# Four edits to an eight-core layer kernel: summed decays in a scan, a convolution tap on another engine, a moved weight queue and deeper row buffers

## The chip, the cores and the metric

One Trainium2 chip, eight cores; each core computes one of the eight batch entries of the same layer, and no data passes between cores. The metric is the device time in microseconds of the slowest core. A profile is one execution, on its slowest core. Engines: PE is TensorE, DVE VectorE, ACT ScalarE, POOL GpSimd, SP SyncE, which only issues DMAs here.

## The reference

A token sequence of 4096 (plus 256 of context), width 1024, in float32. Cut to what matters:

```python
sh1, sc1, g1, sh2, sc2, g2 = split(silu(c) @ w_mod + b_mod, 6)          # modulation, w_mod is 1024 x 6144
prj = modulate(rmsnorm(x), sh1, sc1) @ w_in                             # z, xbc, dt, f
xbc = silu(depthwise_conv(xbc, conv_w) + conv_b)                        # 5 taps, 2048 channels
# scan over chunks of 128 tokens, forward and backward, 4 groups of 4 heads
cb = einsum('bclgn,bcsgn->bcgls', cm, bm)                               # C B of a group, the same for both directions
y_diag = einsum('bcgrls,bcsgrp->bclgrp', cb[:, :, :, None] * exp(seg), xd)
y_off = einsum('bcqgn,bcgrpn->bcqgrp', cm, h_in) * exp(a_cs)[..., None]
y = y_f + flip(y_b) + d_skip * xs;  y = rmsnorm(y * silu(z)) * norm_w
x = x + g1 * (concat([y, fourier_mixer(f)]) @ w_out)
# experts: 32, two of them for each token; rows sorted by expert, blocks of 128 rows
y_rows = (silu(xb @ w_eg[e]) * (xb @ w_eu[e])) @ w_ed[e]
x = x + g2 * segment_sum(y_rows * row_gate);  out = rmsnorm(x) * final_norm
```

## The kernel before

Every engine runs one program, written out by hand: the stages pre, conv, four, scan, out, route, expert and final in this order, each with one function per engine (`pre_pe`, `conv_act`, ...), and a barrier of all engines between stages. Inside a stage an engine executes its instructions strictly in order, and `wait_ge(semaphore, n)` holds all that stand behind it.

**pre** (preamble). For 34 tiles of 128 tokens: `load_x` on SP into one of NXT buffers `xt`, square sum and scaling on ACT (L432, L443), eight transposes on PE (L503), a multiply on DVE (L552) into `utmp`, an addition on POOL (L572) into `uT`. The 12 modulation blocks of 512 columns (`mod_block`, L452 for the first four, L457 for the others) read `wm`, two buffers of 2 MB, filled by `load_wm` on SP; a reload waits for `s_mm`, the block that frees its buffer. Blocks 0 to 3 come ahead of the tiles, blocks 4 to 11 after tiles 2, 5, ... 23 (`BLK_AFTER`); DVE copies each of them out (L557) behind its tile's multiply. The last ten tiles also fold Fourier weights (`fold`), for which `wff` is loaded over `wm[0]`.

**conv.** For 16 chunks cc of 128 channels: nine projections on PE over tokens (L655), evicted by ACT into `pre[cc % 2]` in bfloat16 (L705), five taps on DVE over 4356 positions into `acc[cc % 2]` in float32 (L768 the first, a plain scaling; L771 the other four), then Silu on ACT (L739, L740) into `post`. PE transposes `post` of chunk cc (`turn`) between its projections 2 to 6 of chunk cc+2, and ACT copies the result to `tokb` (L713), which SP stores. So ACT's order is Silu(cc), then the nine evictions of cc+2 with the five copies of cc between them, then Silu(cc+1). PE has four PSUM banks for projections. POOL loads `wcb` and casts expert weights through DRAM beside all this (`cast_weights`).

**scan.** First a backward pass of states, then a loop over 32 chunks j and 4 groups g, 128 units u = 4j + g. PE's order in unit u is `seg(u+1)` (two pairs of matmuls L1140, L1142, one for each direction, exponents into three banks), `off(u)` (L1165, L1166), for g = 0 `cb(j+1)` (L1151), for g = 1 `state` (L1086), and `diag(u)` (L1176). ACT turns the exponents to decays in `eb`, float32, 512 columns for each direction (L1268). DVE's order in unit u is the multiply of both directions by C B into `mt` (L1337, 1024 elements), then `scale_off(u)`, which multiplies what `off(u)` left in PSUM (L1326), and for g = 0 `decay` (L1287). POOL multiplies for the states and sums `tmp` into `yout` (L1019, L1025, L1028); SP loads the backward states `hbr`, three chunks ahead, and every fourth chunk the operands (`load`). `diag(u)` multiplies `mt` with the tokens, for each of four heads once per direction, summed in PSUM.

**out** and **route**: output projection, residual, router; then a list of 96 blocks of 128 rows, sorted by expert. The route stage builds one-hot tiles `rowoh` and `tokoh`, and at its end POOL gathers the first weights and the first NH blocks' rows.

**expert.** Block t (of 96) uses weight buffer t % 4 of `Wgu` (2 MB) and `Wd` (1 MB); a gather is skipped by its index when the buffer's expert stays. PE's order is `gate_up(t)` (L1847), `turn_rows(t+1)` (L1836), `down(t-1)` (L1866), `turn_act(t)`. POOL's order for t: wait until `gate_up(t-4)` is done, gather `Wgu` for t, gather rows of t into `hsblk[t % NH]` (L1794), gather `Wd` for t-1. All these gathers go through one queue.

**final**: two gathers of expert results for each tile, sum, norm, store.

## Time and profile before

| | us |
|---|---|
| median of 3 runs (3072.19 to 3179.57) | 3075.72 |
| profiled execution | 3059.41 |
| its span on the slowest core (cores: 3010.3 to 3057.9) | 3057.9 |
| PE busy | 2149.8 (70%) |
| DVE busy | 1486.5 (49%) |
| ACT busy | 1160.6 (38%) |
| POOL busy | 1105.6 (36%) |

The span is the time from the first to the last instruction of the core shown. Busy time is an average over stages that have different limits, so it doesn't tell what ends last in any of them. The stages of the profiled core, read from the barriers: pre to 272 us, conv to 679, four to 898, scan to 1578 (its loop of 128 units from 1102), out to 2030, route to 2108, expert to 2848, final to the end.

### The profile page before, as it was taken

The page shows a single profiled execution, that of the slowest core. Times are in us where ns is not written, and L with a number is a line of the kernel's source. Part 1 is how long each engine was busy: PE and PEld are TensorE (multiplying, and loading weights), DVE is VectorE, ACT ScalarE, POOL GpSimd, SP SyncE. Part 2 cuts the span into 40 slices and gives each one's busy share as a digit, 9 for nine tenths or more (in the row PEclk, how much of TensorE's full clock was granted, in tenths as well). Part 3 has the DMA queues.
Part 4 walks back from the last instruction along what each step waited for, and adds up shares of the span by engine and source line. Part 5 has one row for each costly group of instructions (what it writes and reads, how often), then busy time and mean ns, then how long its engine had stood idle before and what let it go on. Part 6 is the DMA issues. An engine that isn't in the chain of part 4 may idle for free.

```text
span 3057.9 us, 38321 instructions; the slowest of 8 cores (3010.3 to 3057.9 us)
## 1 busy us (share of the span) xinstructions
PE 2149.8 (70%) x11457; PEld 1077.5 (35%) x11650; DVE 1486.5 (49%) x1672; ACT 1160.6 (38%) x1869; POOL 1105.6 (36%) x746
## 2 busy tenths in 40 slices
PE   5466888727964476899968999935788879769100
PEld 1224444413332332334324555522344434335000
DVE  1124999982123245777744444473233323223456
ACT  2333565521013354666646767711222222112122
POOL 1223000000014344656646777721343434324331
PEclk9778999968987655555559999966899999889655
DMA  8445588929837768675695666517999999995798
GB/s 243 164 164 124 108 167 166 183 78 149 206 106 159 179 167 164 163 169 138 152 198 174 199 199 200 170 62 176 258 259 250 255 267 263 234 240 171 256 327 330
DMA packets 237051, 583.85 MB, mean 191 GB/s; under 512 B 33452, under 2 KB 132268, under 8 KB 216376
## 3 DMA queue, kind: packets, MB, share of 16 engines
q0 software_dynamic: 65744, 245.52, 39.9%
q1 hardware_dynamic: 171112, 335.87, 33.3%
q8 instruction: 105, 1.72, 0.2%
q14 instruction: 90, 0.74, 0.1%
HBM read 796.03 MB, written 221.51 MB: 333 GB/s over the span
## 4 chain that ended last, share of the span: by engine, by line
PE 34%; DMA 29%; DVE 17%; issue 7%; ACT 6%; POOL 5%; SPq 2%; DVEq 0%; ACTq 0%; POOLq 0%; another core or an unknown queue 0%
DMA sb_hsblk<-h_s,sb_tokidx 11%; PE ps_bank L1847 7%; DVE sb_acc L771 6%; DMA out<-sb_of 5%; PE ps_bank L1866 4%; DMA hb_s<-sb_hw 4%; PE ps_bank L1140 3%; PE ps_bank L1142 3%; PE ps_bank L457 2%; DVE sb_mt L1337 2%; POOL sb_x1t L1451 2%; PE ps_bank L836 2%; PE ps_bank L655 2%; DMA sb_xt<-x 2%; PE ps_bank L838 2%
## 5 line engine op out<-in xcount | busy, mean ns | idle before, releaser
L1847 PE MATMUL ps_bank<-sb_Wgu,sb_hTx 128*128 128x512 bf16 x1504 | 349.9, 382 | 4.3 <-ACT sb_hTx L1885 1.3
L771 DVE SCALAR_TENSOR_TENSOR sb_acc<-sb_pre,sb_cpar,sb_acc 128x4356 f32<-128x4356 bf16 x64 | 304.3, 4755 | 7.1 <-DVE sb_acc L771 0.5
L655 PE MATMUL ps_bank<-sb_uT,sb_wcb 128*128 128x512 bf16 (+1 forms) x1122 | 258.0, 385 | 13.2 <-ACT sb_pre L705 7.1
L1337 DVE TENSOR_TENSOR sb_mt<-sb_eb,sb_cbf 128x1024 bf16<-128x1024 f32 x128 | 231.0, 1805 | 13.4 <-ACT sb_eb L1268 13.4
L1866 PE MATMUL ps_bank<-sb_Wd,sb_actT 128*128 128x512 bf16 x736 | 203.7, 426 | 4.1 <-DVE sb_yblk L1912 1.4
L1847 PEld LDWEIGHTS ps_bank<-sb_Wgu,sb_hTx 128*128 128x128 bf16 x1536 | 147.0, 99 | 168.7 <-issue 12.1
L1788 POOL DMA_INDIRECT sb_Wgu<-wgu,sb_widx x96 | 95.4, 993 | 293.7 <-PE ps_bank L1836 183.4
L1921 DVE TENSOR_TENSOR sb_actb<-ps_bank,sb_sgb 128x512 bf16<-128x512 f32 x96 | 66.4, 692 | 277.8 <-ACT sb_sgb L1892 177.6
L1019 POOL TENSOR_TENSOR sb_xdd<-sb_xq,sb_dts 128x1024 bf16<-128x1024 bf16 x66 | 142.1, 2163 | 133.7 <-DMA sb_bq<-tok_s 91.2
L1912 DVE TENSOR_TENSOR sb_yblk<-ps_bank,sb_g 128x512 f32<-128x512 f32 x192 | 123.7, 686 | 120.2 <-PE ps_bank L1866 93.7
L1268 ACT ACTIVATE sb_eb<-ps_bank 128x512 f32<-128x512 f32 x256 | 149.7, 600 | 76.3 <-PE ps_bank L1142 75.5
L1025 POOL TENSOR_TENSOR sb_tmp<-sb_tmp 128x1024 f32<-128x1024 f32 x32 | 101.3, 3164 | 186.1 <-ACT sb_yout L1227 173.0
L1140 PE MATMUL ps_bank<-sb_rh,sb_lh 32*128 32x512 bf16 x256 | 151.9, 593 | 15.0 <-issue 7.6
L1836 PE MATMUL ps_bank<-sb_ident_b,sb_hsblk 128*128 128x128 bf16 x768 | 66.4, 237 | 135.0 <-DMA sb_hsblk<-h_s,sb_tokidx 134.4
L655 PEld LDWEIGHTS ps_bank<-sb_uT,sb_wcb 128*128 128x128 bf16 x1152 | 114.8, 102 | 129.9 <-issue 30.3
L1788 POOL DMA_INDIRECT sb_Wd<-w_ed,sb_widx x96 | 95.0, 989 | 177.0 <-PE ps_bank L1866 151.3
L1885 ACT COPY sb_hTx<-ps_bank 128x512 bf16<-128x512 bf16 x96 | 56.2, 585 | 267.4 <-PE ps_bank L1836 255.9
L1086 PE MATMUL ps_bank<-sb_xdd,sb_bq 128*128 128x256 bf16 x264 | 65.9, 380 | 120.6 <-DVE ps_bank L1287 94.8
L1326 DVE TENSOR_TENSOR sb_tmp<-ps_bank,sb_ea 128x512 f32<-128x512 f32 x128 | 88.1, 689 | 121.5 <-PE ps_bank L1166 121.5
L572 POOL TENSOR_TENSOR sb_uT<-sb_utmp,sb_modT 128x1024 bf16<-128x1024 f32 x34 | 64.6, 1900 | 200.8 <-DVE sb_utmp L552 200.8
L1892 ACT ACTIVATE sb_sgb<-ps_bank 128x512 f32<-128x512 f32 x96 | 57.3, 597 | 205.8 <-DMA sb_xt<-x 99.6
L1287 DVE TENSOR_TENSOR ps_bank<-ps_bank,sb_dts 128x512 f32<-128x512 f32 x128 | 82.8, 692 | 105.8 <-ACT sb_hw L1207 101.8
(261 smaller groups left out, 4385.7 us busy)
## 6 DMA issues: line engine op xcount, KB each, us to landing
y_sorted<-sb_yblk SPq DMA_DIRECT2D x96, 512.0 KB
sb_xt<-x SPq DMA_DIRECT2D x64, 512.0 KB, 5.8
wgu<-w_eg POOLq DMA_DIRECT2D x32, 1024.0 KB, 27.9
wgu<-w_eu POOLq DMA_DIRECT2D x32, 1024.0 KB, 12.7
sb_wm<-w_mod SPq DMA_DIRECT2D x12, 2048.0 KB
sb_tabs<-dft_tab SPq DMA_DIRECT2D x4, 4096.0 KB
sb_xq<-tok_s SPq DMA_DIRECT2D x16, 1024.0 KB, 8.9
y_s<-sb_yout SPq DMA_DIRECT2D x32, 512.0 KB, 5.3
```

What stands on the lines that cost most here:

```text
L655: mm = pe.matmul(psA[g % 4][:, 0:n], lhsT=wb[:, kc, j * 128:(j + 1) * 128], rhs=uT[:, kc, tok0:tok0 + n], start=(kc == 0), stop=(kc == KC ...
L771: dve.scalar_tensor_tensor(out=ab[:, :], in0=pb[:, tap:tap + CL], scalar=cpar[:, cc, tap:tap + 1], in1=ab[:, :], op0=ALU.mult, op1=ALU.add ...
L1019: pool.tensor_tensor(out=s64(xdd[k % 3][:, :]), in0=x64(xq[L % 2], ii), in1=bcast64(dtsv(3 if d == 0 else 5)[:, ORDER[d][n], d, :]), op=AL ...
L1025: pool.tensor_tensor(out=t2[:, 0, :], in0=t2[:, 0, :], in1=t2[:, 1, :], op=ALU.add).then_inc(s_ysum, 1)
L1140: pe.matmul(SEG[v % 3][:, :], lhsT=lh[d][gp, j * 128:(j + 1) * 128], rhs=rh[(j // 4) % 2][d][gp, :, ii * 128:(ii + 1) * 128], start=True, ...
L1142: pe.matmul(SEG[v % 3][:, :], lhsT=ident_b[:, :], rhs=neg[:, d, :, :].rearrange("p r l -> p (r l)"), start=False, stop=True).then_inc(s_se ...
L1268: act.activation(out=eb[u % 2][:, d, :], in_=SEG[v % 3][:, :], func=AF.Exp).then_inc(s_exp, 1)
L1337: dve.tensor_tensor(out=mt[u % 2][:, :, :].rearrange("p d (r l) -> p (d r) l", l=128), in0=eb[u % 2][:, :, :].rearrange("p d (r l) -> p (d ...
L1788: pool.indirect_dma_start(out=wt[t % NSTR][:, :], out_offset=None, in_=src[:, :], in_offset=bass.IndirectOffsetOnAxis(ap=widx[:, b:b + 1], ...
L1847: mm = pe.matmul(dst[:, :], lhsT=hTb[t % 2][:, kc, :], rhs=Wgu[t % NSTR][:, off + kc * 512:off + (kc + 1) * 512], start=(kc == 0), stop=(k ...
L1866: mm = pe.matmul(pd[nb][:, :], lhsT=actT[t % 2][:, fc, :], rhs=Wd[t % NSTR][:, fc * D + nb * 512:fc * D + (nb + 1) * 512], start=(fc == 0) ...
L1912: dve.tensor_tensor(out=yblk[t % NY][:, nb * 512:(nb + 1) * 512], in0=pd[nb][:, :], in1=g12[:, 1, nb * 512:(nb + 1) * 512], op=ALU.mult).t ...
```

## The change

- pre: `load_wm` moves from SP to POOL; blocks 0 to 5 are asked for at the start, the later ones after the POOL addition of the tile that `BLK_AFTER` names. NXT goes from 4 to 7; `csf` and `w4f` are loaded at the start.
- conv: the first tap becomes an ACT instruction, `first_tap(cc)`, behind the nine evictions of its chunk; DVE does four taps.
- scan: DVE adds the decays of both directions (512 elements), does `scale_off(u)`, and then multiplies the sum by C B (512 elements); `diag(u)` has four matmuls in place of eight.
- expert: NH goes from 4 to 8, and the rows of block t + 4 are gathered where those of t were; the one-hot tiles `rowoh` lie at another address.

```diff
-                NXT = 4
+                NXT = 7
...
-                    mt = [sb("mt%d" % i, [128, 2, 512], BF16) for i in range(2)]
+                    mt = [sb("mt%d" % i, [128, 512], BF16) for i in range(2)]
...
-        NH, NY = 4, 4
+        NH, NY = 8, 4
...
-                rowoh = [sb("rowoh%d" % j, [128, NT, 128], F16) for j in range(2)]
+                rowoh = [nc.alloc_sbuf_tensor_at("sb_rowoh%d" % j, [128, NT, 128], F16, offset=dts_at + 8192 * j) for j in range(2)]
...
         def pre_sp(sp):
-            def load_wm(b):
-                if b >= 2:
-                    sp.wait_ge(s_mm, b - 1)
-                sp.dma_start(out=wm[b % 2][:, :, :], in_=w_mod_v[:, :, b * 512:(b + 1) * 512]).then_inc(d_wm[b % 2], 16)
-                sp.dma_start(out=bmr[b % 2][0:1, :], in_=bmod_d[0:1, b * 512:(b + 1) * 512]).then_inc(d_wm[b % 2], 16)
...
-            load_wm(0)
-            load_wm(1)
+            for i in range(4):
+                load_x(i)
             sp.dma_start(out=n2row[:, :], in_=rbig_d[:, 5, :]).then_inc(d_n2, 16)
-            load_x(0)
-            load_x(1)
-            load_wm(2)
-            load_wm(3)
-            load_x(2)
-            load_x(3)
-            load_wm(4)
-            load_wm(5)
+            sp.dma_start(out=csf[:, :], in_=csf_d[:, :]).then_inc(d_fw, 16)
+            sp.dma_start(out=w4f[:, :, :], in_=w_four_d.rearrange("g c d -> c g d")).then_inc(d_fw, 16)
             for i in range(4, NTA):
                 load_x(i)
-                if i % 3 == 2 and 6 + (i - 5) // 3 < 12:
-                    load_wm(6 + (i - 5) // 3)
-                if i == 25:
+                if i == 28:
                     sp.wait_ge(s_mm, 11)
-                    sp.dma_start(out=csf[:, :], in_=csf_d[:, :]).then_inc(d_fw, 16)
-                    sp.dma_start(out=w4f[:, :, :], in_=w_four_d.rearrange("g c d -> c g d")).then_inc(d_fw, 16)
                     sp.dma_start(out=wff[:, :, :], in_=w_in_v[:, :, 3104:3616]).then_inc(d_fw, 16)
...
         def pre_pool(pool):
...
+            def load_wm(b):
+                if b >= 2:
+                    pool.wait_ge(s_mm, b - 1)
+                pool.dma_start(out=wm[b % 2][:, :, :], in_=w_mod_v[:, :, b * 512:(b + 1) * 512]).then_inc(d_wm[b % 2], 16)
+                pool.dma_start(out=bmr[b % 2][0:1, :], in_=bmod_d[0:1, b * 512:(b + 1) * 512]).then_inc(d_wm[b % 2], 16)
+
+            for b in range(6):
+                load_wm(b)
             pool.wait_ge(s_sc, 2)
             for i in range(NTA):
                 which = 1 if i < 2 else 0
                 pool.wait_ge(s_utm, i + 1)
                 pool.tensor_tensor(out=uT[:, :, i * 128:(i + 1) * 128], in0=utmp[i % 2][:, :, :],
                                    in1=modT[:, 0:8, which:which + 1].to_broadcast([128, KC, 128]), op=ALU.add).then_inc(s_uT, 1)
+                if i in BLK_AFTER and BLK_AFTER[i] + 2 < 12:
+                    load_wm(BLK_AFTER[i] + 2)
...
                 if tb == 0 and cc >= 2:
-                    act.wait_ge(s_tap, 5 * (cc - 1))
+                    act.wait_ge(s_tap, 4 * (cc - 1))
+                    act.wait_ge(s_tap0, cc - 1)
...
+            def first_tap(cc):
+                act.wait_ge(s_cev, 9 * cc + 9)
+                if cc >= 2:
+                    act.wait_ge(s_silu2, 2 * (cc - 1))
+                act.activation(out=acc[cc % 2][:, :], in_=pre[cc % 2][:, 0:CL], func=AF.Copy, scale=cpar[:, cc, 0:1]).then_inc(s_tap0, 1)
...
             for cc in range(2):
                 for tb in range(9):
                     evict(cc, tb)
+                first_tap(cc)
...
                         evict(cc + 2, tb)
                         if cc < 12 and 2 <= tb < 7:
                             tok(cc, tb - 2)
+                    first_tap(cc + 2)
...
-                dve.wait_ge(s_cev, 9 * cc + 9)
-                if cc >= 2:
-                    dve.wait_ge(s_silu2, 2 * (cc - 1))
-                dve.tensor_scalar(out=ab[:, :], in0=pb[:, 0:CL], scalar1=cpar[:, cc, 0:1], scalar2=None, op0=ALU.mult).then_inc(s_tap, 1)
+                dve.wait_ge(s_tap0, cc + 1)
...
                 for r in range(4):
-                    for d in range(2):
-                        mm = pe.matmul(YB[:, r * 64:(r + 1) * 64], lhsT=mt[u % 2][:, d, r * 128:(r + 1) * 128],
-                                       rhs=xq[L % 2][:, 2 * g + r // 2, ii, (r % 2) * 64:(r % 2 + 1) * 64], start=(d == 0), stop=(d == 1))
+                    mm = pe.matmul(YB[:, r * 64:(r + 1) * 64], lhsT=mt[u % 2][:, r * 128:(r + 1) * 128],
+                                   rhs=xq[L % 2][:, 2 * g + r // 2, ii, (r % 2) * 64:(r % 2 + 1) * 64], start=True, stop=True)
...
             for u in range(128):
                 j, g = u // 4, u % 4
+                dve.wait_ge(s_exp, 2 * u + 2)
+                dve.tensor_tensor(out=eb[u % 2][:, 0, :], in0=eb[u % 2][:, 0, :], in1=eb[u % 2][:, 1, :], op=ALU.add).then_inc(s_es, 1)
+                scale_off(u)
                 if g == 0:
                     dve.wait_ge(s_cbf, j + 1)
                 if u >= 2:
                     dve.wait_ge(s_dg, u - 1)
-                dve.wait_ge(s_exp, 2 * u + 2)
-                dve.tensor_tensor(out=mt[u % 2][:, :, :].rearrange("p d (r l) -> p (d r) l", l=128), in0=eb[u % 2][:, :, :].rearrange("p d (r l) -> p (d r) l", l=128),
-                                  in1=cbf[j % 2][:, g * 128:(g + 1) * 128].unsqueeze(1).to_broadcast([128, 8, 128]), op=ALU.mult).then_inc(s_mt, 1)
-                scale_off(u)
+                dve.wait_ge(s_es, u + 1)
+                dve.tensor_tensor(out=mt[u % 2][:, :].rearrange("p (r l) -> p r l", l=128), in0=eb[u % 2][:, 0, :].rearrange("p (r l) -> p r l", l=128),
+                                  in1=cbf[j % 2][:, g * 128:(g + 1) * 128].unsqueeze(1).to_broadcast([128, 4, 128]), op=ALU.mult).then_inc(s_mt, 1)
...
                 gather_w(pool, t, Wgu, wgu, d_wgu)
-                pool.wait_ge(s_xhm, t - NH + 1)
-                gather_rows(pool, t)
+                if t + NH - NSTR < NB:
+                    pool.wait_ge(s_xhm, t - NSTR + 1)
+                    gather_rows(pool, t + NH - NSTR)
```

## Rows read from the trace of the kernel before

**Rows 1.** Stretches: length, busy of PE, PEld, DVE, ACT, POOL, clock, DMA share, GB/s.
```profile
0.00:272.00 272.00, 155.32 (x596) 73.09 (x596) 71.01 (x126) 86.42 (x139) 65.06 (x41) 0.80 0.53 178
...
340.00:680.00 340.00, 244.36 (x1369) 126.16 (x1392) 313.93 (x75) 177.46 (x217) 15.26 (x22) 0.88 0.69 147
...
1102.00:1572.00 470.00, 408.62 (x2012) 177.07 (x2041) 343.53 (x318) 277.63 (x534) 263.04 (x123) 0.51 0.72 156
1299.94:1314.06 14.12, 12.97 (x64) 5.62 (x66) 11.02 (x11) 8.89 (x17) 8.38 (x4) 0.50 0.87 204
```

**Rows 2.** Stretches of the preamble, same columns, two periods.
```profile
179.40:203.00 23.60, 12.15 (x43) 5.80 (x43) 5.80 (x8) 7.30 (x13) 5.70 (x3) 0.72 0.42 158
203.00:219.00 16.00, 12.28 (x43) 5.90 (x44) 4.47 (x7) 7.40 (x14) 5.30 (x3) 0.82 0.41 125
```

**Rows 3.** Timeline of the preamble: start, us, engine, instruction [idle before it, releaser].
```profile
56.00 9.10 PE L457 MATMUL ps_bank<-sb_wm,sb_svb 128*128 128x512 f32 x16
...
190.20 14.40 SPq L392 DMA_DIRECT2D sb_xt<-x  x5
...
202.79 9.09 PE L457 MATMUL ps_bank<-sb_wm,sb_svb 128*128 128x512 f32 x16
...
218.62 3.73 PE L457 MATMUL ps_bank<-sb_wm,sb_svb 128*128 128x512 f32 x4
```

**Rows 4.** Waits from 56 to 219 us: us in total, times, longest.
```profile
ACT sb_junk L432 <- DMA sb_xt<-x: 57.2, 7, 10.2
```

**Rows 5.** Timeline of the convolution.
```profile
337.86 0.51 ACT L739 ACTIVATE sb_post<-sb_acc,sb_cpar 128x256 bf16<-128x256 f32 x1
...
443.10 2.48 DVE L768 TENSOR_SCALAR sb_acc<-sb_pre,sb_cpar 128x4356 f32<-128x4356 bf16 x1
...
443.74 3.69 ACT L740 ACTIVATE sb_post<-sb_acc,sb_cpar 128x4096 bf16<-128x4096 f32 x1
445.68 19.33 DVE L771 SCALAR_TENSOR_TENSOR sb_acc<-sb_pre,sb_cpar,sb_acc 128x4356 f32<-128x4356 bf16 x4
...
589.87 1.01 ACT L713 COPY sb_tokb<-ps_bank 128x1024 bf16<-128x1024 bf16 x1 [10.12 <-DMA tok_s<-sb_tokb]
...
601.58 0.58 ACT L705 CAST sb_pre<-ps_bank 128x512 bf16<-128x512 f32 x1 [1.14 <-PE ps_bank L655]
```

**Rows 6.** Waits of PE in the expert stage.
```profile
PE ps_bank L1836 <- DMA sb_hsblk<-h_s,sb_tokidx: 134.4, 27, 23.5
```

**Rows 7.** The stretch of the expert stage in which weights flow.
```profile
2120.00:2780.00 660.00, 541.33 (x2995) 269.84 (x3049) 197.68 (x338) 148.67 (x254) 248.08 (x254) 0.91 0.95 249
```

**Rows 8.** DMA rate of the preamble, 0 to 272 us, in 40 slices.
```profile
GB/s 73 285 331 211 320 314 268 263 319 36 250 291 0 1 358 182 2 133 404 3 0 342 198 0 138 398 8 0 330 260 104 74 393 133 149 163 77 2 76 240
```

**Rows 9.** Timeline of the scan's loop, one unit, and one disturbed multiply.
```profile
1303.46 0.60 PE L1140 MATMUL ps_bank<-sb_rh,sb_lh 32*128 32x512 bf16 x1
...
1305.46 0.42 PE L1165 MATMUL ps_bank<-sb_hw,sb_CTq 128*128 128x256 bf16 x1
1305.68 0.42 PE L1166 MATMUL ps_bank<-sb_hbr,sb_CTq 128*128 128x256 bf16 x1
...
1305.89 0.63 PE L1176 MATMUL ps_bank<-sb_xq,sb_mt 128*128 128x64 bf16 x8
...
1306.21 0.69 DVE L1326 TENSOR_TENSOR sb_tmp<-ps_bank,sb_ea 128x512 f32<-128x512 f32 x1 [1.18 <-PE ps_bank L1166]
1306.46 0.60 PE L1140 MATMUL ps_bank<-sb_rh,sb_lh 32*128 32x512 bf16 x1
...
1306.81 1.22 DVE L1337 TENSOR_TENSOR sb_mt<-sb_eb,sb_cbf 128x1024 bf16<-128x1024 f32 x1
...
1311.08 2.73 DVE L1337 TENSOR_TENSOR sb_mt<-sb_eb,sb_cbf 128x1024 bf16<-128x1024 f32 x1
...
1314.06 0.58 PE L1176 MATMUL ps_bank<-sb_xq,sb_mt 128*128 128x64 bf16 x8 [0.68 <-DVE sb_mt L1337]
```

**Rows 10.** Waits of PE from 1212 us to the scan's end.
```profile
PE ps_bank L1165 <- DMA sb_hbr<-hb_s: 21.5, 1, 21.5
```

More of the change, by code:

```diff
@@ L366, in build @@
         d_const, d_n2 = sem1("d_const"), sem1("d_n2")
-        d_wm = [sem1("d_wm%d" % i) for i in range(2)]
+        d_wm = [sem("d_wm%d" % i) for i in range(2)]
         d_x = [sem1("d_x%d" % i) for i in range(NXT)]
@@ L573, in pre_pool @@
                                    in1=modT[:, 0:8, which:which + 1].to_broadcast([128, KC, 128]), op=ALU.add).then_inc(s_uT, 1)
+                if i in BLK_AFTER and BLK_AFTER[i] + 2 < 12:
+                    load_wm(BLK_AFTER[i] + 2)
             pool.wait_ge(s_uT, NTA)
+            for i in range(2):
+                pool.wait_ge(d_wm[i], 32 * 6)
         d_cpar = sem2("d_cpar")
@@ L733, in conv_act @@
                 qb = post[cc % 2]
-                act.wait_ge(s_tap, 5 * cc + 5)
+                act.wait_ge(s_tap, 4 * cc + 4)
                 if cc >= 2:
@@ L761, in conv_dve @@
                               in1=abc[:, :].unsqueeze(1).to_broadcast([128, NTA, 32]), op=ALU.mult).then_inc(s_dtv, 1)
-            dve.wait_ge(s_pre0, 2)
             for cc in range(16):
                 pb, ab = pre[cc % 2], acc[cc % 2]
-                dve.wait_ge(s_cev, 9 * cc + 9)
-                if cc >= 2:
-                    dve.wait_ge(s_silu2, 2 * (cc - 1))
-                dve.tensor_scalar(out=ab[:, :], in0=pb[:, 0:CL], scalar1=cpar[:, cc, 0:1], scalar2=None, op0=ALU.mult).then_inc(s_tap, 1)
+                dve.wait_ge(s_tap0, cc + 1)
                 for tap in range(1, 5):
-                    dve.wait_ge(s_tap, 5 * cc + tap)
+                    if tap >= 2:
+                        dve.wait_ge(s_tap, 4 * cc + tap - 1)
                     dve.scalar_tensor_tensor(out=ab[:, :], in0=pb[:, tap:tap + CL], scalar=cpar[:, cc, tap:tap + 1], in1=ab[:, :],
```

4 lines of the change are left out of this document (2 added, 2 removed).

## The prediction

> **What bounds the kernel now.** The program is a chain of stages separated by barriers, so I first cut the span into its stages and read busy time, clock and DMA share of each [rows 1]. The reader is to see that no engine bounds the whole. For each stage the diff touches I then read the waits and one period of the timeline. In the preamble nothing is busy: in most three-tile periods the DMA share is 0.42 and PE works 12 us of 23.6; the last one, whose x tiles were there, took 15.8 us [rows 2, 3], and ScalarE waited 57.2 us for x tiles [rows 4]. In the convolution VectorE is busy 314 of 340 us [rows 1]: its period is one 2.48 us tap and four of 4.83 [rows 5], 21.8 us. In the scan's loop over 128 units (u = 4j+g) PE is busy 409 of 470 us at half clock and VectorE 344 [rows 1]; both are near, and the order between them decides. In the expert stage PE waits 134.4 us in 27 waits for gathered rows [rows 6], while the DMA engines are already busy 0.95 of the 660 us where weights flow [rows 7].
>
> **Preamble: w_mod to GpSimd's queue, seven x buffers.** SyncE now issues x loads behind each w_mod load, and a w_mod load waits for a modulation block: five x loads were issued only when the block ended, at 190.2 [rows 3], and the next tiles came 9 us later. After the change x runs up to seven tiles ahead. What then ends each period is the in-order chain of three tiles plus one block on PE, which stands uncovered in the last period: 202.79 to 218.62, 15.8 us, with x already there [rows 3]. VectorE is held in this chain too, as its copy of the block stands ahead of the next tile's reciprocal. There are seven such periods from block to block; before they took 162.6 us (56.0 to 218.6, the last included), after 7 x 15.8 = 111, plus 1 us for the longer VectorE step in one period: -51 us. Each moves 2 MB of w_mod and 1.5 MB of x, 220 GB/s, below the 330 that this stage shows [rows 8], so DMA doesn't take over. Against it stands the start: 3.5 MB of x, 0.9 MB of constants and 4 MB of w_mod are now asked for at once from two queues. By the slices of 6.8 us [rows 8] 2 MB had moved by 12 us, 4 MB by 18 us; sharing evenly, the first block starts some 4 us later and the second later again by as much: +8 us (bounds 0, if w_mod is served first, to 12). GpSimd issues 24 DMAs more, about 1.6 us for two by its other issues, at a point where it waits for VectorE anyway; its wait for the block holds only additions whose input comes after that block. Sum -43 us, bounds -52 to -30.
>
> Of the queue, the Trainium skill (Trainium Kernel Development and Optimization, Key Constraints) says that DMAs issued from SyncE, ScalarE and GpSimd share the same 16 engines and that more issuers only save issue time; by it this part would be worth 0. The rows speak for a gain from order, not from a second queue, as x stood behind a semaphore wait and not behind data.
>
> **Convolution: first tap on ScalarE.** VectorE loses 16 x 2.48 us. ScalarE gains 16 passes over 4356 elements; the nearest row is the 4096-element Silu at 3.69 us [rows 5], scaled 3.9, with its wait 4.1. Where this lies matters: ScalarE's order is Silu(cc), nine evictions of cc+2 with the token copies between them, first tap of cc+2, and only then Silu(cc+1). The evictions are paced by PE, which stops at the first transpose until Silu is done. From Silu's start to the last eviction there are twelve such stretches, the first beginning at 337.86 and the last ending at 602.16; without the idle time between them they sum to 232.8 us, mean 19.4, shortest 17.3 [rows 5]. Before they fitted under VectorE's 21.8. Now each is 19.4 + 4.1 = 23.5 us, more than VectorE's new 19.4: ScalarE with PE becomes the bound, with 232.8 + 12 x 4.1 = 282.0 us where there were 264.3, +17.7; the 10.1 us wait for the token buffer [rows 5] is in both. The start shifts by 4 us, since the tap of cc=1 stands ahead of the dts exponentials and the first Silu. The last channels, without token copies, are bound by VectorE again and gain about 3 x 2.5 = 7. Sum +15 us; bounds 0 (if all stretches were of 17.3) and +28.
>
> The Trainium skill (Perfetto Trace Analysis, Optimizing Scalar/DVE Operations) says that offloading to ScalarE may make sense where VectorE is saturated; by it this part gives up to -40 us. VectorE is saturated here, which the row bears out, but the other engine's chain has 2.4 us free in a mean period and is asked for 4.1.
>
> **Scan: sum of decays, then one multiply.** Removed: four of eight 64-column matmuls of each unit. The eight take 1305.89 to 1306.46, 0.57 us [rows 9], so -0.285 us of PE. On VectorE one multiply of 1024 elements, 1.22 us undisturbed [rows 9], becomes an add and a multiply of 512; half of 1.22 plus the fixed part visible between 1024 and the 0.69 us of a 512-element step [rows 9] gives 0.68 each, so 0.14 more, not less. The decisive thing is the order. Before, the multiply of u stood ahead of scale_off(u) on VectorE; now scale_off(u) is between add and multiply. scale_off(u) waits for off(u), and off(u) stands on PE right ahead of diag(u), which waits for the multiply. PE can't pass diag(u), so it stops there in every unit. The loop is then closed and every piece has a row [rows 9]: second off matmul to scale_off's start 0.53 (1305.68 to 1306.21), to VectorE's next step 0.60, multiply 0.68, its end to diag 0.25 (1313.81 to 1314.06): 2.06 us from off to diag. Then diag 0.285, the four seg matmuls of the next unit but one 2.00 (1303.46 to 1305.46), first to second off 0.22. Sum 4.57 us per unit, 18.3 per j, where a j took 14.1 [rows 1]. The cb and state matmuls, 1.3 us per j, stand between off and diag and vanish in the stop. The add isn't on this path: its exponentials are done before off. GpSimd slows VectorE's steps with two SBUF operands, 1.22 to 2.73 us [rows 9], and is busy 8.4 us of a j [rows 1], which covers nearly two units; I add 0.5 us each for two multiplies, near the 1.5 us that 1024 elements lost: 19.2 to 19.3 us per j (bounds 18.3 and 20.5). The loop: 32 x 19.2 = 614, plus a stall for the loads of h in the sixth j, 21.5 us now [rows 10], of which the slower loop leaves half: 625 against 470 us. Sum +155 us, bounds +115 (no disturbance, no stall) and +205. The clock is at 0.5, the lower level of 1.2 GHz, already [rows 1], and can't fall further.
>
> **Experts: rows eight blocks ahead.** The gather of rows for block t stood in GpSimd's queue just behind the 2 MB weights of the same block. Asking four blocks earlier brings the rows in time, but then gate_up(t) waits for those weights, which landed just ahead of the rows. What is won is one small transfer and the down and transposing work of PE ahead of gate_up, in so far as DMA has room: 5% of 660 us, 33 us [rows 7]. I take -15 us, bounds 0 and -33. Four more gathers before barrier 6, 5 us, hide under the arrival of the first rows. The one-hot tiles' new address costs nothing: that stage works on nothing else there.
>
> **Sum.** -43 + 15 + 155 - 15 = +112 us on the profiled execution's 3059.4 us (span 3057.9) gives 3171. The median of the runs, 3075.7, is 16 us above that execution; I forecast for a median, 3188 us.
>
> **The rivals.** (A) The scan's stop doesn't occur, and PE gains its matmuls: 128 x 0.285 = -36 in place of +155: 2997 us, faster. For it: PE is the busier engine. Against: the queue order has no way round. (B) The convolution keeps VectorE as its bound: -40 in place of +15: 3133. For it: the shortest stretches, 17.3 + 4.1, are under 21.8. (C) Two queues at once give w_mod and x nothing, slower service cancelling the order: 0 in place of -43: 3231. For it: the even sharing at the start; against it: DMA share 0.42. (D) The waits for rows vanish whole, -134 in place of -15: 3069. Against it: the DMA share of 0.95.
>
> **How the numbers follow.** Forecast 0.62 (own range 3140 to 3230), A 0.06, B 0.13, C 0.12, D 0.04, mixtures 0.03. The range 3125 to 3240 holds the forecast, B and C and most of the scan's bounds. About 2% (61 us) is what a measurement of this kernel can tell from no change: under 3014 lies A, 0.06; between 3014 and 3137 D, most of B and a fringe of the forecast, 0.16; above it 0.78.
>
> **What would show it.** In the changed profile: seg to seg on PE 4.6 us and more, with PE waiting some 1.6 us for VectorE's multiply before nearly every diag; preamble periods near 16 us; ScalarE, not VectorE, ending the wait before the taps, at 21.5 to 23.5 us a channel; PE waits in the expert stage moved from hsblk to Wgu. The prediction is wrong if the scan's loop is under 585 us, above all if the multiply waits for nothing.

## The result and the profile after

| | before | after |
|---|---|---|
| median of the runs | 3072.46 us (10 runs, 3068.08 to 3179.57) | 3231.88 us (10 runs, 3202.47 to 3314.19) |
| profiled execution | 3059.41 us, span 3057.9 | 3209.45 us, span 3207.9 |
| ratio after / before | | 1.0452, 95% interval 1.0423 to 1.048 |

The changed kernel is slower, by 139 us on 3072 by the ratio and by 150.0 us between the two profiled executions. The forecast was 3188 us in a range of 3125 to 3240. In some executions of either kernel half of the chip runs at a lower clock; the ratio leaves them out, the medians don't, so a median of few runs can lie well above its profiled execution.

The slowest core is core 2 in both, so one stage can be laid beside the other. Read at the first or last instruction of each stage, on core 2:

| stage | before | after | difference | predicted |
|---|---|---|---|---|
| preamble (to the store of the folded weights) | 263.6 | 229.1 | -34.5 | -43 |
| convolution | 387.5 | 418.1 | +30.6 | +15 |
| scan, the loop of 128 units | 469.4 | 618.9 | +149.5 | +155 |
| experts | 739.5 | 744.1 | +4.6 | -15 |
| all others | 1197.9 | 1197.7 | -0.2 | 0 |
| span | 3057.9 | 3207.9 | +150.0 | +112 |

First the stretches of the changed kernel, in the columns of [rows 1]: the convolution, the scan's loop, four of its units, and 660 us of the expert stage [rows 7].
```profile
324.00:664.00 340.00, 248.80 (x1325) 127.64 (x1348) 266.21 (x56) 221.78 (x223) 12.19 (x20) 0.85 0.70 139
1097.60:1716.70 619.10, 407.97 (x1501) 139.54 (x1528) 388.05 (x446) 279.11 (x533) 241.61 (x123) 0.50 0.51 120
1302.61:1320.97 18.36, 12.61 (x47) 4.36 (x48) 11.41 (x13) 8.93 (x17) 7.68 (x4) 0.50 0.41 90
2262.00:2922.00 660.00, 533.47 (x2957) 264.27 (x3012) 192.97 (x334) 147.84 (x251) 247.00 (x250) 0.91 0.97 247
```
In the loop PE is as busy as before (408 us), but in 619 us and not in 470: it lost 150 us to waiting. That half of the diag matmuls are gone doesn't show in this number: the records of its matmuls overlap, their own times sum to 524 us before and 498 after, and they overlap less where PE stops in every unit. VectorE is busy 388 us where it was 344. In the convolution VectorE fell from 314 to 266 us and ScalarE rose from 177 to 222.

Now one unit of the loop in the timeline, which answers to [rows 9]: L1170 is the second off matmul, L1329 is scale_off, L1344 the multiply, L1337 the sum of the decays, L1179 the four diag matmuls, L1144 the first seg matmul of a later unit.
```profile
1305.15 0.42 PE L1170 MATMUL ps_bank<-sb_hbr,sb_CTq 128*128 128x256 bf16 x1
1305.68 0.69 DVE L1329 TENSOR_TENSOR sb_tmp<-ps_bank,sb_ea 128x512 f32<-128x512 f32 x1 [2.72 <-PE ps_bank L1170]
1306.29 0.68 DVE L1344 TENSOR_TENSOR sb_mt<-sb_eb,sb_cbf 128x512 bf16<-128x512 f32 x1
1306.88 0.68 DVE L1337 TENSOR_TENSOR sb_eb<-sb_eb 128x512 f32<-128x512 f32 x1
...
1307.22 0.37 PE L1179 MATMUL ps_bank<-sb_xq,sb_mt 128*128 128x64 bf16 x4 [1.65 <-DVE sb_mt L1344]
...
1307.56 0.58 PE L1144 MATMUL ps_bank<-sb_rh,sb_lh 32*128 32x512 bf16 x1
```
The ring is closed as forecast: off at 1305.15, scale_off 0.53 later, the multiply 0.61 after that, diag at 1307.22, which is 2.07 us from off to diag (forecast 2.06). The diag before it was at 1302.61, so a unit takes 4.61 us (forecast 4.57). The groups of the loop, with the counts in x, say how often: busy us, mean ns, idle time ahead and its releaser.
```profile
L1337 DVE TENSOR_TENSOR sb_eb<-sb_eb 128x512 f32<-128x512 f32 x128 | 171.2, 1337 | 12.3 <-ACT sb_eb L1271 12.3
L1344 DVE TENSOR_TENSOR sb_mt<-sb_eb,sb_cbf 128x512 bf16<-128x512 f32 x128 | 112.3, 877 | 0.0
L1329 DVE TENSOR_TENSOR sb_tmp<-ps_bank,sb_ea 128x512 f32<-128x512 f32 x128 | 88.6, 692 | 227.5 <-PE ps_bank L1170 227.5
L1179 PE MATMUL ps_bank<-sb_xq,sb_mt 128*128 128x64 bf16 x512 | 47.4, 232 | 198.8 <-DVE sb_mt L1344 198.8
```
PE waits 198.8 us for VectorE and VectorE 227.5 us for PE: two engines that wait for each other in turn.

The preamble: the blocks on PE and one period, as in [rows 2, 3]. First the kernel before, whose blocks 0 and 1 are one line:
```profile
14.93 15.94 PE L452 MATMUL ps_bank<-sb_wm,sb_svec 128*2 128x512 f32 x32 [14.93 <-DMA sb_bmr<-bmod]
...
33.84 7.03 PE L452 MATMUL ps_bank<-sb_wm,sb_svec 128*2 128x512 f32 x16 [2.63 <-DMA sb_bmr<-bmod]
```
and the changed kernel:
```profile
17.70 9.15 PE L437 MATMUL ps_bank<-sb_wm,sb_svec 128*2 128x512 f32 x16 [17.70 <-DMA sb_bmr<-bmod]
29.76 7.03 PE L437 MATMUL ps_bank<-sb_wm,sb_svec 128*2 128x512 f32 x16 [2.92 <-DMA sb_bmr<-bmod]
...
43.73 9.78 PE L437 MATMUL ps_bank<-sb_wm,sb_svec 128*2 128x512 f32 x16 [6.61 <-DMA sb_bmr<-bmod]
...
67.94 7.56 PE L442 MATMUL ps_bank<-sb_wm,sb_svb 128*128 128x512 f32 x11
...
179.54 9.76 PE L442 MATMUL ps_bank<-sb_wm,sb_svb 128*128 128x512 f32 x16
```
```profile
163.50:179.40 15.90, 12.66 (x41) 5.66 (x40) 4.45 (x7) 6.74 (x11) 5.11 (x4) 0.70 0.67 207
179.50:229.10 49.60, 44.48 (x201) 29.59 (x198) 31.18 (x63) 22.36 (x36) 19.81 (x11) 0.75 0.26 82
```
From block 4 to block 11 it is 111.6 us (forecast 112, before 162.6), but block 4 itself comes 11.9 us later than before, and the stretch behind block 11 takes 49.6 us in place of 45.0.

The convolution, ScalarE's order in one channel, as in [rows 5]: L710 is the first tap, L745 and L746 the Silu, L704 the evictions; and VectorE's wait for the first tap over the stage.
```profile
449.09 3.92 ACT L710 ACTIVATE sb_acc<-sb_pre,sb_cpar 128x4356 f32<-128x4356 bf16 x1
452.92 0.49 ACT L745 ACTIVATE sb_post<-sb_acc,sb_cpar 128x256 bf16<-128x256 f32 x1
...
472.23 0.58 ACT L704 CAST sb_pre<-ps_bank 128x512 bf16<-128x512 f32 x1 [1.14 <-PE ps_bank L653]
472.96 3.92 ACT L710 ACTIVATE sb_acc<-sb_pre,sb_cpar 128x4356 f32<-128x4356 bf16 x1
476.79 0.49 ACT L745 ACTIVATE sb_post<-sb_acc,sb_cpar 128x256 bf16<-128x256 f32 x1
```
```profile
DVE sb_acc L775 <- ACT sb_acc L710: 73.6, 13, 16.9
```
The period is 23.87 us, a stretch of 19.9 from the Silu to the last eviction and the tap behind it; VectorE, whose four taps take 19.3, stands 4.5 us of it idle. The first 35 us of the stage, before and after, show what PE's clock was there:
```profile
291.00:326.00 35.00, 34.05 (x149) 16.18 (x153) 17.41 (x5) 11.41 (x21) 2.43 (x4) 0.93 0.39 69
255.00:290.00 35.00, 34.30 (x130) 15.04 (x134) 10.80 (x3) 12.55 (x17) 0.00 (x0) 0.76 0.54 71
```

Last the waits of PE in the expert stage, which answer to [rows 6].
```profile
PE ps_bank L1873 <- DMA sb_Wd<-w_ed,sb_widx: 64.3, 22, 9.0
PE ps_bank L1854 <- DMA sb_Wgu<-wgu,sb_widx: 55.5, 17, 6.6
...
PE ps_bank L1843 <- DMA sb_hsblk<-h_s,sb_tokidx: 23.6, 1, 23.6
```
The rows are waited for once, at the start. Their 134.4 us have become 143.4 us of waiting, 119.8 of it for weights.

### The profile page after: what moved, and what is told of

It is laid out like the page before. It is cut to its first block, busy times and chain, and to the rows that moved or that the text cites. A ratio compares the mean times of both kernels' runs of the same rounds, so it can differ in the third digit from the quotient of the medians.

```text
span 3207.9 us, 37567 instructions; the slowest of 8 cores (3136.5 to 3207.9 us)
## 1 busy us (share of the span) xinstructions
PE 2179.1 (68%) x10949; PEld 1051.4 (33%) x11138; DVE 1496.8 (47%) x1784; ACT 1223.1 (38%) x1885; POOL 1104.3 (34%) x770
## 4 chain that ended last, share of the span: by engine, by line
PE 39%; DMA 29%; DVE 10%; issue 8%; ACT 8%; POOL 3%; SPq 1%; DVEq 0%; ACTq 0%; POOLq 0%; another core or an unknown queue 0%
DMA sb_Wd<-w_ed,sb_widx 7%; PE ps_bank L653 7%; PE ps_bank L1854 6%; DMA sb_Wgu<-wgu,sb_widx 5%; DMA out<-sb_of 5%; DVE sb_mt L1344 3%; PE ps_bank L1146 3%; PE ps_bank L1144 3%; DMA hb_s<-sb_hw 3%; PE ps_bank L1873 3%; PE ps_bank L442 2%; ACT sb_eb L1271 2%; PE ps_bank L840 2%; PE ps_bank L842 2%; POOL sb_x1t L1457 2%
## 5 line engine op out<-in xcount | busy, mean ns | idle before, releaser
L1854 PE MATMUL ps_bank<-sb_Wgu,sb_hTx 128*128 128x512 bf16 x1504 | 374.8, 402 | 60.1 <-DMA sb_Wgu<-wgu,sb_widx 55.5
L653 PE MATMUL ps_bank<-sb_uT,sb_wcb 128*128 128x512 bf16 (+1 forms) x1122 | 271.8, 399 | 13.5 <-ACT sb_pre L704 8.0
L1873 PE MATMUL ps_bank<-sb_Wd,sb_actT 128*128 128x512 bf16 x736 | 188.2, 401 | 69.5 <-DMA sb_Wd<-w_ed,sb_widx 64.3
L1029 POOL TENSOR_TENSOR sb_tmp<-sb_tmp 128x1024 f32<-128x1024 f32 x32 | 85.0, 2655 | 372.8 <-DVE sb_tmp L1329 372.8
L1329 DVE TENSOR_TENSOR sb_tmp<-ps_bank,sb_ea 128x512 f32<-128x512 f32 x128 | 88.6, 692 | 227.5 <-PE ps_bank L1170 227.5
L1179 PE MATMUL ps_bank<-sb_xq,sb_mt 128*128 128x64 bf16 x512 | 47.4, 232 | 198.8 <-DVE sb_mt L1344 198.8
L1337 DVE TENSOR_TENSOR sb_eb<-sb_eb 128x512 f32<-128x512 f32 x128 | 171.2, 1337 | 12.3 <-ACT sb_eb L1271 12.3
L1023 POOL TENSOR_TENSOR sb_xdd<-sb_xq,sb_dts 128x1024 bf16<-128x1024 bf16 x66 | 129.0, 1963 | 118.9 <-DMA sb_bq<-tok_s 103.8
L1144 PE MATMUL ps_bank<-sb_rh,sb_lh 32*128 32x512 bf16 x256 | 151.4, 591 | 7.7 <-issue 3.3
L1230 ACT COPY sb_yout<-ps_bank 128x256 f32<-128x256 f32 x128 | 47.6, 372 | 258.9 <-PE ps_bank L1179 258.9
L1905 ACT COPY sb_actT<-ps_bank 128x512 bf16<-128x512 bf16 x96 | 56.2, 585 | 216.9 <-PE ps_bank L1863 188.8
L1146 PE MATMUL ps_bank<-sb_neg,sb_ident_b 128*128 128x512 bf16 x228 | 138.2, 606 | 0.0
L1794 POOL DMA_INDIRECT sb_Wd<-w_ed,sb_widx x96 | 95.7, 997 | 111.9 <-PE ps_bank L1873 86.8
```

The source lines that it names most:

```text
L653: mm = pe.matmul(psA[g % 4][:, 0:n], lhsT=wb[:, kc, j * 128:(j + 1) * 128], rhs=uT[:, kc, tok0:tok0 + n], start=(kc == 0), stop=(kc == KC ...
L1023: pool.tensor_tensor(out=s64(xdd[k % 3][:, :]), in0=x64(xq[L % 2], ii), in1=bcast64(dtsv(3 if d == 0 else 5)[:, ORDER[d][n], d, :]), op=AL ...
L1144: pe.matmul(SEG[v % 3][:, :], lhsT=lh[d][gp, j * 128:(j + 1) * 128], rhs=rh[(j // 4) % 2][d][gp, :, ii * 128:(ii + 1) * 128], start=True, ...
L1146: pe.matmul(SEG[v % 3][:, :], lhsT=ident_b[:, :], rhs=neg[:, d, :, :].rearrange("p r l -> p (r l)"), start=False, stop=True).then_inc(s_se ...
L1337: dve.tensor_tensor(out=eb[u % 2][:, 0, :], in0=eb[u % 2][:, 0, :], in1=eb[u % 2][:, 1, :], op=ALU.add).then_inc(s_es, 1)
L1794: pool.indirect_dma_start(out=wt[t % NSTR][:, :], out_offset=None, in_=src[:, :], in_offset=bass.IndirectOffsetOnAxis(ap=widx[:, b:b + 1], ...
```

## The experiments

Names with b_ are the kernel before with one part of the change, names with a_ the changed kernel with one part altered.

**b_scan: the scan's edit alone.** The kernel before with the sum, the multiply behind scale_off and the four diag matmuls.

> The kernel before with the scan edit alone. Theory (the order on VectorE): the whole loss of the scan comes with this edit by itself; its loop of 128 units takes 610 to 625 us where before it took 470, the kernel 3072 + 150 = 3222 us. Rival (part of the loss comes from the other edits, which shift the casts and loads that run beside the loop): loop under 580 us, kernel under 3190.

3216.22 us in the profiled execution, against 3059.41 for the kernel before (the median of the five runs, 3277.69, lies well above it). The stretch of the loop, core 2:
```profile
1123.00:1743.00 620.00, 411.27 (x1514) 139.35 (x1515) 370.67 (x425) 274.13 (x514) 246.50 (x125) 0.51 0.52 125
```
The loop takes 619.4 to 619.7 us on the eight cores, as in the changed kernel. This edit alone makes the scan's whole loss.

**a_mulfirst: the same sum, the order mended.** Only the place of one call differs.
```
 dve: eb0 = eb0 + eb1
-scale_off(u)
 dve: mt = eb0 * cbf          (the multiply)
+scale_off(u)
```

> The changed kernel with scale_off(u) moved behind the multiply on VectorE, nothing else. Theory (the order): PE no longer stops ahead of diag; the loop goes to what VectorE's own steps sum to in the changed profile, 128 x (1.34 + 0.88 + 0.69) + 45 = 417 us, with some waiting 430 to 460, and the kernel to 3232 - 175 = 3057 us. Rival (two VectorE steps with two SBUF operands each are what costs, GpSimd disturbs them): the loop stays above 550 us and the kernel above 3150.

3094.61 us, ratio to before 1.0034 (0.9993 to 1.0074); against the changed kernel's 1.0452 that is 128 us back. The loop fell to 504, 488 and 499 us on cores 0, 2 and 5. So the order makes some 115 to 131 of the 150 us, and 18 to 39 stay, which was not expected (430 to 460 us were). Core 2 shows where:
```profile
L1343 DVE TENSOR_TENSOR sb_mt<-sb_eb,sb_cbf 128x512 bf16<-128x512 f32 x125 | 190.4, 1523 | 13.4 <-DVE sb_eb L1337 0.5
L1337 DVE TENSOR_TENSOR sb_eb<-sb_eb 128x512 f32<-128x512 f32 x124 | 98.0, 790 | 0.0
...
L1179 PE MATMUL ps_bank<-sb_xq,sb_mt 128*128 128x64 bf16 x500 | 49.6, 240 | 74.2 <-DVE sb_mt L1343 74.2
```
A step that takes 0.68 us undisturbed takes 1.52 in the mean, and PE still waits 74 us for it. The two steps together are 2.31 us of a unit; in the kernel before the single multiply of 1024 elements takes 1.81 in the mean:
```profile
L1337 DVE TENSOR_TENSOR sb_mt<-sb_eb,sb_cbf 128x1024 bf16<-128x1024 f32 x128 | 231.0, 1805 | 13.4 <-ACT sb_eb L1268 13.4
```

**a_lag: scale_off one unit later.** scale_off(u-1) stands between sum and multiply, so that VectorE never waits there for the newest off.
```
 dve: eb0 = eb0 + eb1
-scale_off(u)
+if u >= 1: scale_off(u - 1)
 dve: mt = eb0 * cbf
 ...
+scale_off(127)               (after the loop)
```

> The changed kernel with scale_off one unit late: VectorE does add(u), scale_off(u-1), multiply(u). Theory (what was left over the loop before, 488 to 504 against 466 to 470 us, is the gap between an add and the multiply that needs its result): with scale_off(u-1) in the gap the loop takes 455 to 475 us, kernel 3065. Rival (what was left is GpSimd's disturbance of two steps with two SBUF operands): 485 to 505 us, kernel 3092.

3062.83 us (3057.06 to 3064.65, 4 runs); the loop took 471 us on core 2 and 486 to 488 on cores 0, 3 and 5, in part as the theory and in part as the rival had it. PE's wait for the multiply is 26.0 us on core 2. With the ring opened either way, the rewritten scan reaches the time of the old one at best, though PE has 36 us of matmuls less.

**b_gpsmall and a_mf_gpsmall: GpSimd's sums made small.** The kernel before, and a_mulfirst, with GpSimd's two additions of each j (the two directions' off parts, and onto the diag part) over 64 columns in place of 1024; the other columns of these sums are left out.
```
-pool: t2[:, 0, :]    = t2[:, 0, :] + t2[:, 1, :];       yo += t2[:, 0, :]
+pool: t2[:, 0, 0:64] = t2[:, 0, 0:64] + t2[:, 1, 0:64]; yo[:, 0:64] += t2[:, 0, 0:64]
```

> The kernel before, GpSimd's two sums of each j over 64 columns in place of 1024 (their results are left out). Theory (VectorE's steps with two SBUF operands run long while GpSimd's sums run): the mean of the 1024-element multiply falls from 1.81 us to 1.2-1.35 us, PE's wait for it from 24 us to near 0, and the loop from 466-470 us to 440-455 us. Rival (they run long for another reason, the DMA traffic or ScalarE's writes): mean 1.7 us or more, loop 460 or more.

> The changed kernel with the multiply ahead of scale_off, and GpSimd's two sums over 64 columns (their results are left out). Theory (what stayed lost in the scan after the order was mended, 488 to 504 us against 466 to 470, is GpSimd's hold on two VectorE steps in place of one: 1.52 + 0.79 us of them in a unit against 1.81): the multiply falls from 1.52 us to some 0.7, the sum of both to 1.4-1.6, PE's wait for it from 74 us to under 20, and the loop to 425-450 us, no longer than the same edit of the kernel before. Rival (the remainder is the chain add, semaphore, multiply itself, whatever their length): the loop stays over 475 us and PE's wait over 50.

b_gpsmall: 3034.11 us, ratio 0.9892 (0.9861 to 0.9922), loop 419, 434 and 444 us on cores 0, 2 and 3. a_mf_gpsmall: 3021.95 us, ratio 0.9852 (0.9824 to 0.988), loop 449, 426 and 421 us on cores 0, 2 and 5. The multiply of b_gpsmall, with its loop's stretch, both core 2:
```profile
L1337 DVE TENSOR_TENSOR sb_mt<-sb_eb,sb_cbf 128x1024 bf16<-128x1024 f32 x127 | 164.2, 1293 | 6.4 <-ACT sb_eb L1268 6.3
```
```profile
1090.00:1550.00 460.00, 359.84 (x1999) 164.68 (x2031) 277.28 (x316) 273.10 (x534) 126.58 (x125) 0.62 0.78 166
```
and those of a_mf_gpsmall:
```profile
L1337 DVE TENSOR_TENSOR sb_eb<-sb_eb 128x512 f32<-128x512 f32 x127 | 89.4, 704 | 3.0 <-ACT sb_eb L1271 3.0
L1343 DVE TENSOR_TENSOR sb_mt<-sb_eb,sb_cbf 128x512 bf16<-128x512 f32 x127 | 87.9, 692 | 13.6 <-DVE sb_eb L1337 0.5
...
L1179 PE MATMUL ps_bank<-sb_xq,sb_mt 128*128 128x64 bf16 x508 | 53.1, 246 | 4.4 <-DVE sb_mt L1343 3.4 <-ACT sb_yout L1230 1.0
```
```profile
1098.00:1545.00 447.00, 387.79 (x1497) 154.61 (x1525) 290.81 (x444) 275.71 (x533) 117.94 (x125) 0.50 0.83 173
```
The disturbance is gone (1.52 to 0.69 us, 1.81 to 1.29 us), and in a_mf_gpsmall PE's wait fell from 74.2 to 3.4 us. What was left over in a_mulfirst is gone with it: both loops are now about equal, 421 us in b_gpsmall and 429 in a_mf_gpsmall in the mean of the eight cores. Two things missed or cloud the comparison. In b_gpsmall PE's wait for the multiply stayed at 24.6 us, where near 0 had been expected. And both loops now hold a longer wait of PE for the loads of h on core 2: 31.1 us in b_gpsmall (21.5 before) and 22.2 in a_mf_gpsmall (3.1 in a_mulfirst). The four matmuls saved on PE buy nothing even here. The stretches show one difference: b_gpsmall was granted 0.62 of the clock, a_mf_gpsmall 0.50, and PE is busy 360 us with the eight matmuls and 388 with the four.

**b_pre and b_pre_head: the preamble's edit alone, then with the first two w_mod loads first.** b_pre takes over seven x buffers, the order of SyncE's queue and w_mod on GpSimd's. b_pre_head puts two loads back:
```
+for b in (0, 1): sp.dma_start(wm[b], bmr[b])      (head of SyncE's queue)
 for i in range(4): load_x(i)
 ...
-for b in range(6): load_wm(b)                     (GpSimd's queue)
+for b in range(2, 6): load_wm(b)
```

> The kernel before with the preamble edit alone. Theory (the preamble gives part of its gain back through PE's clock): the preamble up to the store of wab takes 232 us in place of 264, but the convolution behind it, unchanged, takes 397 to 410 us in place of 382 to 387 with a lower granted clock in its first chunks; kernel 3076 - 15 = 3061 us. Rival (nothing is given back; what the changed kernel lost in the convolution is all from the first tap): convolution at 387, kernel 3042.

> The kernel before with the preamble edit alone, and the first two w_mod loads put back at the head of SyncE's queue, ahead of the x loads (the other ten stay with GpSimd). Theory (the denser preamble's late start, block 4 at 67.9 against 56.0 us, comes from w_mod sharing the DMA engines with seven x tiles): block 4 comes back to 57 to 61 us, the preamble's end falls from 222-224 us to 212-217, and the kernel goes to some 3030 us, 40 us (1.3%) under the kernel before. Rival (the start is set by the total of what is asked for, or the lost time of later blocks stays): block 4 is early but the end stays at 220-224, and the time at 3040. The other stages as before: convolution 381 to 397 us, scan loop 463 to 471.

b_pre: 3039.79 us (3027.03 to 3053.36, 4 runs), the preamble 223.7, 223.6 and 221.6 us on cores 0, 2 and 5, which is -33 to -43 (on all eight cores -31 to -43); on core 2 block 4 stands at 66.69 and block 11 at 178.62, 111.9 us apart. b_pre_head: 3050.68 us, ratio 0.9929 (0.9901 to 0.9956): so the preamble's edit without the other three beats both kernels, by 22 us in this comparison. The two loads at the head bring nothing: the preamble ends at 225.5, 226.1 and 224.6. Its first blocks on PE, core 2:
```profile
14.64 16.11 PE L440 MATMUL ps_bank<-sb_wm,sb_svec 128*2 128x512 f32 x32 [14.64 <-DMA sb_bmr<-bmod]
...
46.64 8.61 PE L440 MATMUL ps_bank<-sb_wm,sb_svec 128*2 128x512 f32 x16 [15.55 <-DMA sb_bmr<-bmod]
...
69.68 1.16 PE L445 MATMUL ps_bank<-sb_wm,sb_svb 128*128 128x512 f32 x1
```
Blocks 0 and 1 are early and end by 31 us, but the third waits 15.55 us for its weights, until 46.64. In the kernel before it began at 33.84. What is asked for beside w_mod, the seven x tiles and the 0.9 MB of constants, delays the third w_mod load, whichever queue the first two are in: from 6 to 42 us the DMA engines' share is 0.98 or more in each 6 us. Which of the two weighs more was not tried. The expectation that the start comes back once the first two loads are ahead of x is refuted. The preamble's 33 to 43 us are not all in the whole time, 22 to 30 us shorter. Part of the difference lies in the convolution, at 380 to 398 us in these two kernels where it was 380 to 389. With the preamble's edit ScalarE waits longer for the token buffer's stores, 30.0 us in b_pre on core 2 where it was 12.7; why these stores land later was not tried. The other thing expected of b_pre, a lower clock at the convolution's start, didn't come: its eight cores were granted 0.91 to 1.00 in the stage's first 35 us, the kernel before 0.91 to 0.96.
```profile
L710 ACT COPY sb_tokb<-ps_bank 128x1024 bf16<-128x1024 bf16 (+1 forms) x60 | 53.8, 896 | 34.8 <-DMA tok_s<-sb_tokb 30.0 <-PE ps_bank L663 4.4
```

**b_conv and a_convold: the first tap.** b_conv is the kernel before with the first tap on ScalarE; a_convold is the changed kernel with it back on VectorE.
```
-dve.tensor_scalar(acc = pre[:, 0:CL] * cpar[:, cc, 0:1])      (VectorE, ahead of taps 1 to 4)
+act.activation(acc = Copy(pre[:, 0:CL]) * cpar[:, cc, 0:1])   (ScalarE, behind the ninth eviction)
```

> The kernel before with the convolution edit alone. Theory (the forecast's sum for this stage, ScalarE's chain of 19.4 + 4.1 us per channel chunk): the stage takes 402 us in place of 387, kernel 3091 us. Rival (VectorE stays the bound): 350 us, kernel 3040. Second rival (ScalarE's longer chain keeps PE's clock down in every chunk, mean stretch 19.9 and not 18.7 without the buffer wait): 410 us, kernel 3100.

> The changed kernel with the convolution as before (first tap on VectorE). Theory (ScalarE's chain is the bound): the convolution from first projection to the Fourier stage goes back from 418 us to 388, kernel 3232 - 29 = 3203 us. Rival (8 of those 29 us come from a lower granted clock at the convolution's start, 0.76 against 0.93, which the denser preamble brings): the start keeps its low clock and only 20 us come back, kernel 3212.

b_conv: 3092.3 us (3087.75 to 3168.29, 5 runs), the stage 413.6, 411.8 and 413.1 us on cores 0, 2 and 5, +24 to +32 (on all eight cores +17 to +32), and nearer to the second rival's 410 than to the theory's 402. a_convold: 3194.29 us (3193.07 to 3196.84, 4 runs), ratio 1.0384 (1.034 to 1.0428), the stage 413.9, 392.6 and 405.0 us. VectorE's wait in b_conv, core 2:
```profile
DVE sb_acc L777 <- ACT sb_acc L712: 90.7, 14, 20.4
```
On the kernel before the part costs 17 to 32 us of its stage. On the changed kernel, taking it back gives 25.5 us on core 2, 7 on core 5, and on core 0 the stage is 5 us longer (408.8 before that); in the mean of the eight cores it gives 18 us. The old convolution is itself slower behind the new preamble. On the four cores that were granted 0.77 to 0.81 of the clock in the stage's first 35 us the first Silu began 53 to 55 us into the stage, on the four that were granted 0.93 or more 45 to 47 us; and ScalarE waited 26 to 38 us for the token buffer's stores on cores 0, 2 and 5, as in b_pre. VectorE in b_conv is freed of 40 us of work and waits 90.7 us for the engine that took it.

**a_nh4 and a_ytwice: the expert stage.** a_nh4 is the changed kernel with rows four blocks ahead and the old order of the gathers. a_ytwice stores half of each block's result a second time, to a tensor of its own, 25 MB more through the DMA engines and no other work.
```
-NH, NY = 8, 4
+NH, NY = 4, 4                                                  (a_nh4; gather_rows(t) behind gather_w(t))
+sp.dma_start(out=y_dup[block], in_=yblk[t % NY][0:64, :])      (a_ytwice)
```

> The changed kernel with four row buffers and the gathers of rows as before. Theory (DMA bounds the stage, the wait has only moved from rows to weights): the expert stage stays at 740 to 745 us, kernel within 8 us of the changed one, 3232. Rival (earlier rows are worth the work of PE that goes ahead of gate_up, the forecast's 15 us, and something else lost it): the stage takes 755 us or more, kernel 3247.

> The changed kernel which stores half of each expert block a second time, into a tensor that nobody reads: 25 MB more beside the stage's 174 MB, on SyncE's queue, with no new wait on PE. Theory (DMA bounds the expert stage, so earlier rows win nothing): the stage takes 60 to 95 us more than 744, kernel 3300 us. Rival (the stage is bound by the order of the gathers and their latency, and DMA has room): under 20 us more, kernel 3245.

a_nh4: 3233.65 us, ratio 1.0448 (1.0384 to 1.0512), as the changed kernel's 1.0452; the stage takes 701.4, 748.9 and 722.6 us on cores 0, 2 and 5, against 700.0, 744.1 and 716.7; over the eight cores it is from 20 us shorter to 23 longer. PE waits for rows again:
```profile
PE ps_bank L1842 <- DMA sb_hsblk<-h_s,sb_tokidx: 151.6, 35, 22.1
```
151.6 us of one name in place of 143.4 of three. One pair of executions can't price so small a part, but all profiled executions together can, as each kernel here has either four or eight row buffers. The mean of the stage over the eight cores is 728.5 to 735.8 us in the seven profiled executions with four (the kernel before, the five b_ kernels and a_nh4) and 721.3 to 726.3 in the five with eight (a_ytwice left out). That is 9 us in the mean, from 0 to 18 by core, and 4 and 0 on cores 2 and 3, where the stage is longest. The one pair that differs in nothing else, a_nh4 and the changed kernel, gives 4.5 us in the mean of the cores, so the part is worth some 5 to 9 us.

a_ytwice: 3269.16 us (3253.18 to 3357.16, 5 runs), the stage 65 to 70 us longer on cores 0, 2 and 5, 66 us in the mean of the eight, and PE's waits for Wd and Wgu grew to 100.7 and 69.1 us. At the 247 GB/s of the stretch above 25 MB are 102 us (an estimate), so two thirds of them showed in the time: the DMA engines bound the stage for the most part.

## Why the prediction held, and where it was off

**Scan, +155 forecast, +149.5 measured: the mechanism and the price held.** The ring's pieces, taken from rows of the kernel before, gave 4.57 us for a unit; it is 4.61. The mean with GpSimd's disturbance was forecast at 19.2 to 19.3 us per j; 618.9 / 32 is 19.34. The loop was forecast at 625, since half of the 21.5 us stall for h was to stay: PE no longer waits for h at all. b_scan and a_mulfirst show that it is this edit and, for 115 us and more of it, this order. Rival A (PE gains its matmuls, 2997 us) fell: with the order mended the loop is still 18 to 39 us longer than the old one, and with GpSimd's sums small no shorter than the old one with the same sums.

**Preamble, -43 forecast, -34.5 measured: the start was under-priced.** The seven periods came out at 111.6 us, for 112 forecast: with x there the period of the row above takes 15.90 us, near the 15.8 of the chain of three tiles and a block on PE. The start was put at +8 us, from the first and the second w_mod load sharing evenly with x. It is +11.9: 2.8 us at the first block (17.70 against 14.93), and by the third 9.9 (43.73 against 33.84). I had counted the delay of two loads and not of the third, which b_pre_head shows to be the one that decides. The other 4.6 us are the granted clock behind block 11. The row above shows 44.48 us of PE for 201 matmuls at 0.75; b_pre has 0.94 there, and 37.03 us for as many:
```profile
178.60:223.60 45.00, 37.03 (x201) 24.38 (x198) 30.21 (x63) 22.35 (x35) 19.17 (x11) 0.94 0.27 82
```
As b_pre was granted 0.94 behind the same dense periods, the edit doesn't force the lower clock. The profiled executions with this preamble fall into two groups: the changed kernel, a_mulfirst, a_convold and a_nh4 were granted 0.75 to 0.77 in this stretch on core 2, and their preambles take 230 to 232 us in the mean of the eight cores; the others (a_lag 0.95, b_pre 0.94 in theirs) take 223 to 225. Why one execution is in the one group and another in the other stays open. Rival C, nothing from the queue, fell. The rule of the Trainium skill behind it (Trainium Kernel Development and Optimization, Key Constraints: queues share the engines) agrees with the trace in what it says, as the third load came late whichever queue held the first two. The gain of 33 to 43 us came with x loads that no longer stand behind a wait for a block. The edit moves w_mod to another queue and deepens the x buffers from four to seven, and no run tells the two apart.

**Convolution, +15 forecast, +30.6 measured: right engine, size off.** ScalarE with PE became the bound, and rival B, the rule of the Trainium skill that offloading to ScalarE may make sense (Perfetto Trace Analysis, Optimizing Scalar/DVE Operations), fell with b_conv: 24 us lost on core 2 where it would gain 40. The terms: twelve stretches and taps were forecast at 282.0 us and took 288.8 (314.27 to 603.05), because the mean stretch of 19.4 without idle time held several of 17.3 to 17.5. In the changed kernel only the first is so short, the steady stretch is 19.9, and the last holds the wait for the token buffer, at 26.7. The steady period, 23.87, lay just over the 23.5 of the forecast. The start, from the first projection to the first Silu, was forecast at +4, the tap of the second channel; it was +12.3 (46.7 to 59.0 us). The traces of all cores tell what the rest is. b_conv has the tap and a clock as before (0.91 to 0.96 in the first 35 us): its start is 52.0 us on core 2 and 50.8 to 54.3 on all, so the tap costs 5.3. In the changed kernel itself cores 0 and 1 were granted 0.93 and 0.91 and start in 51.9 and 52.5 us, the other six 0.76 to 0.81 and start in 56.0 to 59.6: on core 2 the other 7.0 us go with the lower clock. The tail gave 6 for 7. So 6.8 + 8.3 + 1 us make up the missing 15.6, within the rounding.

**Experts, -15 forecast, +4.6 measured on core 2: outside its bounds of 0 and -33, and over-priced in the mean too.** The step that failed is the one which gave the gain the 5% of the DMA engines' time that seemed free. With 0.95 of the DMA busy [rows 7] there was little to win, and the waits changed their name from rows to weights, at nearly the same sum; the text had named Wgu, and Wd holds the larger part (64.3 against 55.5 us). The share is now 0.97 with the stage of core 2 no shorter. All profiled executions together put the part at -5 to -9 us in the mean of the cores and at -4 on core 2, so some 9 of the 19.6 us missing on core 2 are the scatter between two executions. It can't be told from 0 in the whole time (a_nh4 against the changed kernel). Rival D fell.

**The sum**: +112 forecast, +150 measured; of the 38 us missing, 8.5 are the preamble's, 15.6 the convolution's, 19.6 the experts', less 5.5 of the scan. The range held because it had been drawn to rival C at its upper end; the forecast's own range, 3140 to 3230, holds the profiled 3209 and not quite the median of 3232. Three of the four terms missed to the same side, so the errors didn't cancel; the mechanism of the largest term is what the forecast got right.
